# The order of eight units inside a head of a hybrid decode step: state units and gate units in blocks of four

## The chip, the cores and the metric

The kernel runs on one core of a Trainium2 chip. The metric is the device time of one execution in microseconds (us). A core has a matrix engine (TensorE, PE in the profile; its weight loads are PEld), a vector engine (VectorE, DVE), a scalar engine (ScalarE, ACT), a general engine (GpSimd, POOL) and a queue engine (SyncE, SP) that here issues loads and stores. Each engine works through its own list of instructions in order; between engines only semaphores order the work.

## The reference

One layer of a decoder is applied to 272 prompt tokens (16 of them learned) and to 64 tokens of 8 running sequences; all is fp32.

```python
xn = rmsnorm(x, g_mix)
z = xn @ w_in + b_in      # q, k, v, gates i and f, o, u, c, b, ga, gb
h = mlstm(q, k, v, ig, lf)          # four heads of 256; running sequences start from a state C, n, m
# for the running sequences, in each head:
#   num = w_inter * (q @ C) + s @ v        den = w_inter * (q . n) + sum(s)
#   C_new = decay * C + k.T @ (wk * v)
h_a = sigmoid(zo) * h
y_b = zb * causal_conv(zc * zu, w_conv)
merged = sigmoid(zga) * (h_a @ p_a) + sigmoid(zgb) * (y_b @ p_b)
x = x + merged @ w_o
x = x + relu(rmsnorm(x, g_ffn) @ w_up) ** 2 @ w_down
```

The results are the two normalised outputs, the new states C, n, m and the last rows of the convolution.

## The kernel before

**Units.** Every weight matrix is streamed from memory in units of 512 rows by 256 columns (512 KB). A unit passes four steps. SyncE loads it into one of four places of a ring (`raw`, L440; L481 for a unit of the state). ScalarE rounds it to the matrix engine's fast fp32 form, the high part (`split`, L648), VectorE subtracts that from the original, the low part (`split`, L1006). TensorE multiplies: high weights by high activations, high by low and low by high, 24 matmuls of 128x128 by 320 or 336 tokens (`unit` and `blocks`; all matmuls through the helper `product` bear L1549). Four units make one group of 256 columns, accumulated in PSUM; VectorE then evacuates the group with a scale (L1262) and ScalarE adds the bias (`add_bias`, L779 and L782).

**The ring.** TensorE waits at a unit for the semaphore `low_done` (VectorE's half of the split), a split waits for `unit_used` of the unit four positions earlier, and a load for `low_done` of the unit four earlier. Both splitting engines work three positions ahead (`LEAD`): in the list of ScalarE and of VectorE, the step for position p begins with the split of position p + 3, and behind it stands whatever else belongs to position p.

**A head.** A loop over four heads has 24 positions each, whose groups the list `ORDER` gives (L108): 0 to 3 are the units of q, 4 to 7 of k, 8 to 11 of v, 12 to 19 are two kinds of unit mixed, 20 to 23 the output gate. In positions 12 to 19 before: state units (`G_C`; the title of the change calls them units of query times states) and units of group 3, which are those of `zb`, the gate on the convolution's output; "gate units" below. A state unit's weights are pieces of the running states C instead of a weight matrix, and its matmuls are only four, of 512 columns each, all into one bank (`M[2]`): the masked queries times high and low part of the state. `PART` numbers the units within their group, `W0_HEAD` sets at which column of the ring a split begins, and `LAST_C` is the position of the last state unit.

**What hangs on fixed positions.** Other work of the head is tied to positions, not to groups. On TensorE: behind position 13 the transposes of v (`by_token` at L1704 and L1705, and L1755), ten matmuls that wait for the biased v and for `kw_low_ready`; behind position 18 the block that forms numerator, denominator and the prompt's state (L1767 to L1776 and more), which waits for the low part of v, the key weights and C_q. On ScalarE: behind split 14 (position 11) the rounding of key weights (L828 to L831) and then the bias of v, which waits for its evacuation; then split 15 (position 12); split 16 (position 13) and behind it the copies of the transposed v (L836 to L840); at position 17 the copy of the finished state product (C_q, L844). On VectorE: the evacuation of v behind split 14, then split 15 and the low parts of the key weights (L1329 to L1332), split 16 and the low parts of v (L1336, L1339), split 17, split 18.

The lines that tie the transposes and the two kinds of unit to the order, on TensorE:

```python
                    if g == G_C:
                        ...
                        pe.wait_ge(low_done, RING + base + p + 1)
                    ...
                    if p == 13:
                        pe.wait_ge(biased, GH * h + 3)
                        pe.wait_ge(s_kwl, h + 1)
                        by_token(kT)
```

Of the kernel before, what the change touches and what calls it, by code (L numbers as in the profile page):

```python
# [43 lines left out]
def build(nc, x_prompt, x_sample, state_C, state_n, state_m, state_conv, meta, g_mix, w_in, b_in,  # L44
# [49 lines left out]
    NU = D // (P * UK)  # L94
# [10 lines left out]
    UCH = 2 * NU * NMG  # L105

    G_C = 5
    ORDER = [0] * NU + [1] * NU + [2] * NU + [G_C, 3, G_C, 3, G_C, G_C, 3, 3] + [4] * NU  # L108
    W0_HEAD = [0 if g in (1, 2, G_C) else T0 for g in ORDER] + [T0] * LEAD
    PART = [ORDER[:p].count(g) for p, g in enumerate(ORDER)]  # L110
    LAST_C = max(p for p, g in enumerate(ORDER) if g == G_C)

# [9 lines left out]
    with ExitStack() as ctx:  # L122
# [288 lines left out]
        def _(sp):  # L411
# [61 lines left out]
            with sp.Fori(0, H) as h:  # L473
                for p, (g, u) in enumerate(zip(ORDER, PART)):
                    if g != G_C:
# [1071 lines left out]
        def _(pe):  # L1547
# [160 lines left out]
            with pe.Fori(0, H) as h:  # L1708
                for p in range(UH):
                    g, u, base = ORDER[p], PART[p], U_HEAD + UH * h  # L1710
                    if g == G_C:
# [251 lines left out]
```

## Time and profile before

| | |
|---|---|
| median of 3 runs | 1792.91 us (1792.64 to 1793.0) |
| profiled execution | 1792.59 us |
| its span, first to last instruction | 1790.8 us |
| TensorE busy | 1780.1 us (99%) |
| VectorE busy | 949.2 us (53%) |
| ScalarE busy | 707.1 us (39%) |
| granted TensorE clock, mean | 0.999 |
| DMA | 292.86 MB, mean 164 GB/s |

The span is the time from the first to the last instruction of the profiled execution. The engines overlap, so their busy times don't add up. A matmul is shown longer than the distance to the next one, since matmuls are pipelined; the distance between starts tells what one costs. A timeline's row gives the start, the time that the row covers, and in brackets how long the engine was idle before it and what released it. In a timeline, instructions of the same kind that follow one another are merged into one row with their count.

### The profile page before, as it was taken

How to read it: one execution, taken by the hardware profiler on the slowest of the kernel's cores; microseconds unless marked ns; L12 is line 12 of the kernel's file. 1: busy time of each engine (PE TensorE's matmuls, PEld its weight loads, DVE VectorE, ACT ScalarE, POOL GpSimd, SP SyncE). 2: the span in 40 equal slices, each digit the busy share in tenths (PEclk: the TensorE clock that was granted, in tenths of full speed). 3: DMA queues.
4: the chain of work that ended last, by engine and by line, in shares of the span. 5: the costliest groups of instructions: out<-in, count | busy, mean ns of one | idle time of the engine just before them, and what ended most of it. 6: DMA issues, size and time to landing. Idle time of an engine off the chain costs nothing.

```text
span 1790.8 us, 33505 instructions
## 1 busy us (share of the span) xinstructions
PE 1780.1 (99%) x12497; PEld 1773.6 (99%) x12497; DVE 949.2 (53%) x1082; ACT 707.1 (39%) x863; POOL 40.9 (2%) x87
## 2 busy tenths in 40 slices
PE   9999999999999999999999999999999999999998
PEld 8999999999999999999999999999999999999998
DVE  6666657566744444445565544455445544455543
ACT  6345454545533333334443333333333333333443
POOL 2001000000000000000000000000000000000000
PEclk9999999999999999999999999999999999999999
DMA  8546767686655455545445444444444544554452
GB/s 236 153 118 201 189 204 208 197 226 195 184 172 153 146 159 155 149 155 161 152 143 164 157 155 155 154 152 153 157 154 145 162 155 154 153 159 156 141 163 95
DMA packets 293652, 292.86 MB, mean 164 GB/s; under 512 B 10742, under 2 KB 291222, under 8 KB 293608
## 3 DMA queue, kind: packets, MB, share of 16 engines
q1 hardware_dynamic: 282260, 282.12, 51.7%
q10 hardware_dynamic: 11044, 9.81, 1.6%
q8 instruction: 29, 0.48, 0.1%
q0 software_dynamic: 304, 0.34, 0.1%
q14 instruction: 15, 0.12, 0.0%
HBM read 280.05 MB, written 12.17 MB: 163 GB/s over the span
## 4 chain that ended last, share of the span: by engine, by line
PE 99%; DMA 0%; SPq 0%; ACT 0%; ACTq 0%; issue 0%
PE ps L1549 97%; PE ps L1887 0%; DMA raw<-in_w_in_dram 0%; PE ps L1571 0%; PE ps L1705 0%; PE ps L1704 0%; PE ps L1774 0%; PE ps L1776 0%; SPq L417 0%; PE ps L1767 0%; SPq L419 0%; PE ps L1768 0%; PE ps L1770 0%; PE ps L1822 0%; PE ps L1755 0%
## 5 line engine op out<-in xcount | busy, mean ns | idle before, releaser
L1006 DVE TENSOR_TENSOR w_split<-raw,w_split 128x1024 fp32r<-128x1024 f32 x511 | 619.0, 1223 | 552.9 <-ACT w_split L648 549.9
L1549 PE MATMUL ps<-x_high,w_split 128*128 128x320 f32 (+2 forms) x4864 | 807.7, 306 | 0.3 <-ACT w_split L680 0.2
L648 ACT ACTIVATE w_split<-raw 128x1024 fp32r<-128x1024 f32 x511 | 531.7, 1055 | 634.1 <-PE ps L1549 627.2
L1549 PEld LDWEIGHTS ps<-x_high,w_split 128*128 128x128 f32 x4864 | 726.3, 188 | 2.2 <-issue 0.7
L1549 PE MATMUL ps<-x_low,w_split 128*128 128x320 f32 (+2 forms) x2432 | 447.3, 306 | 0.0
L1549 PEld LDWEIGHTS ps<-x_low,w_split 128*128 128x128 f32 x2432 | 375.8, 188 | 0.0
L1549 PE MATMUL ps<-u_high,w_split 128*128 128x320 f32 x2048 | 332.3, 304 | 0.0
L1549 PEld LDWEIGHTS ps<-u_high,w_split 128*128 128x128 f32 x2048 | 302.1, 188 | 0.0
L1549 PE MATMUL ps<-u_low,w_split 128*128 128x320 f32 x1024 | 186.6, 304 | 0.0
L1549 PEld LDWEIGHTS ps<-u_low,w_split 128*128 128x128 f32 x1024 | 156.9, 188 | 0.0
L1549 PE MATMUL ps<-merged_high,w_split 128*128 128x320 f32 x512 | 83.1, 304 | 0.0
L938 ACT ACTIVATE u_high<-u_squared 128x640 f32 (+1 forms) x32 | 23.6, 739 | 137.4 <-DVE u_squared L1475 137.4
L1549 PEld LDWEIGHTS ps<-merged_high,w_split 128*128 128x128 f32 x512 | 75.5, 188 | 0.0
L1549 PE MATMUL ps<-merged_low,w_split 128*128 128x320 f32 x256 | 46.7, 304 | 0.0
L1512 DVE TENSOR_TENSOR x_T<-ps,x_T 128x640 f32 (+1 forms) x31 | 25.6, 825 | 38.4 <-PE ps L1549 38.4
L1470 DVE SCALAR_TENSOR_TENSOR u_relu<-ps,r_bc 128x640 f32<-128x640 f32 x32 | 26.4, 825 | 36.8 <-PE ps L1549 36.8
L1477 DVE TENSOR_TENSOR u_low<-u_squared,u_high 128x640 f32 (+1 forms) x32 | 26.4, 826 | 34.0 <-ACT u_high L938 34.0
L1549 PE MATMUL ps<-y_b_high,w_split 128*128 128x320 f32 x256 | 42.8, 304 | 0.0
L1549 PE MATMUL ps<-h_a_high,w_split 128*128 128x320 f32 x256 | 42.8, 304 | 0.0
L1549 PEld LDWEIGHTS ps<-merged_low,w_split 128*128 128x128 f32 x256 | 39.2, 188 | 0.0
L1549 PEld LDWEIGHTS ps<-y_b_high,w_split 128*128 128x128 f32 x256 | 38.1, 188 | 0.0
L1549 PEld LDWEIGHTS ps<-h_a_high,w_split 128*128 128x128 f32 x256 | 38.1, 188 | 0.0
(306 smaller groups left out, 777.4 us busy)
## 6 DMA issues: line engine op xcount, KB each, us to landing
raw<-in_w_in_dram SPq DMA_DIRECT2D x175, 512.0 KB, 4.0
raw<-in_w_up_dram SPq DMA_DIRECT2D x128, 512.0 KB, 3.8
raw<-in_w_down_dram SPq DMA_DIRECT2D x128, 512.0 KB, 3.4
raw<-in_w_o_dram SPq DMA_DIRECT2D x32, 512.0 KB, 3.9
C_state<-in_state_mlstm_C_dram SPq DMA_DIRECT2D x16, 512.0 KB, 7.1
raw<-in_state_mlstm_C_dram SPq DMA_DIRECT2D x16, 512.0 KB, 4.3
out_dram<-C_state ACTq DMA_DIRECT2D x8, 1024.0 KB, 8.2
raw<-in_p_a_dram SPq DMA_DIRECT2D x16, 512.0 KB, 4.5
```

Source lines behind the costliest of these rows:

```text
L648: a.activation(wh[:, s % RING, :, w0:w0 + GC], raw[:, s % RING], ACT.Copy).then_inc(high_done, 1)
L938: a.activation(uh[:, ds(GB * j, GB), T0:T], uq[:], ACT.Copy).then_inc(s_uh, 1)
L1006: v.tensor_tensor(wl[:, s % RING, :, w0:w0 + GC], raw[:, s % RING], wh[:, s % RING, :, w0:w0 + GC].bitcast(F32), ALU.subtract).then_inc(lo ...
L1470: v.scalar_tensor_tensor(ur[:], ACC[pair][:, :, 0:TO], 0.0, scale_u, ALU.max, ALU.mult) \
L1477: v.tensor_tensor(ul[:, ds(GB * j, GB), T0:T], uq[:], uh[:, ds(GB * j, GB), T0:T].bitcast(F32), ALU.subtract).then_inc(s_ul, 1)
L1512: v.tensor_tensor(x2, ACC[pair][:, :, 0:TO], x2, ALU.add).then_inc(evacuated, 1)
L1549: return pe.matmul(out, lhsT, rhs, start=start, stop=stop)
```

## The change

In `ORDER` the eight positions 12 to 19 change from state, gate, state, gate, state, state, gate, gate to four state units followed by four gate units.

```diff
     G_C = 5
-    ORDER = [0] * NU + [1] * NU + [2] * NU + [G_C, 3, G_C, 3, G_C, G_C, 3, 3] + [4] * NU
+    ORDER = [0] * NU + [1] * NU + [2] * NU + [G_C] * NU + [3] * NU + [4] * NU
     W0_HEAD = [0 if g in (1, 2, G_C) else T0 for g in ORDER] + [T0] * LEAD
     PART = [ORDER[:p].count(g) for p, g in enumerate(ORDER)]
     LAST_C = max(p for p, g in enumerate(ORDER) if g == G_C)
```

All that is tied to a position keeps its position. `LAST_C` becomes 15 instead of 17. SyncE's loads follow the order: four of state pieces, then four of weights, each still behind its wait for `low_done`. The lists of ScalarE and VectorE keep their sequence; only the columns where a split writes and the number in C_q's wait differ.

TensorE's list from position 12 to the first transpose of v, before (`w_split,q_masked` is a state unit; `x_high,w_split` and `x_low,w_split` are a gate unit; in brackets stands what a row waits for):

```order
L1549 MATMUL ps<-w_split,q_masked 128x512 [waits low_done]
L1549 MATMUL ps<-w_split,q_masked 128x512 x3
L1726 REGISTER_ALU
L1619 REGISTER_ALU [waits evacuated]
L1549 MATMUL ps<-x_high,w_split 128x320 [waits low_done]
L1549 MATMUL ps<-x_high,w_split 128x320 x3
L1549 MATMUL ps<-x_low,w_split 128x320 x4
L1549 MATMUL ps<-x_high,w_split 128x320 x8
L1549 MATMUL ps<-x_low,w_split 128x320 x4
L1549 MATMUL ps<-x_high,w_split 128x320 x4
L1751 REGISTER_ALU
L1704 MATMUL ps<-ident,k_T 128x128 [waits kw_low_ready,biased]
```

And the same place now:

```order
L1549 MATMUL ps<-w_split,q_masked 128x512 [waits low_done]
L1549 MATMUL ps<-w_split,q_masked 128x512 x3
L1716 REGISTER_ALU
L1549 MATMUL ps<-w_split,q_masked 128x512 [waits low_done]
L1549 MATMUL ps<-w_split,q_masked 128x512 x3
L1751 REGISTER_ALU
L1704 MATMUL ps<-ident,k_T 128x128 [waits kw_low_ready,biased]
```

Between the end of v (position 11) and the transposes there stand now two state units, eight matmuls, where there were one state unit and one gate unit, 28 matmuls.

TensorE's list from the last two transposes of v on, before (positions 14 and the beginning of 15):

```order
L1755 MATMUL ps<-ident,k_T 80x128 x2
L1716 REGISTER_ALU
L1549 MATMUL ps<-w_split,q_masked 128x512 [waits low_done]
L1549 MATMUL ps<-w_split,q_masked 128x512 x3
L1619 REGISTER_ALU
L1549 MATMUL ps<-x_high,w_split 128x320 [waits low_done]
```

And now (positions 14, 15 and the beginning of 16):

```order
L1755 MATMUL ps<-ident,k_T 80x128 x2
L1716 REGISTER_ALU
L1549 MATMUL ps<-w_split,q_masked 128x512 [waits low_done]
L1549 MATMUL ps<-w_split,q_masked 128x512 x3
L1716 REGISTER_ALU
L1549 MATMUL ps<-w_split,q_masked 128x512 [waits low_done]
L1549 MATMUL ps<-w_split,q_masked 128x512 x3
L1726 REGISTER_ALU
L1619 REGISTER_ALU [waits evacuated]
L1549 MATMUL ps<-x_high,w_split 128x320 [waits low_done]
```

The first gate unit stands at position 16, behind two state units that follow the transposes; all four gate units then follow one another up to position 19.

## Rows read from the trace of the kernel before

**Rows 1.** The page, part 1: busy time (share of the span), instructions.

```profile
PE 1780.1 (99%) x12497; PEld 1773.6 (99%) x12497; DVE 949.2 (53%) x1082; ACT 707.1 (39%) x863; POOL 40.9 (2%) x87
```

**Rows 2.** Busy time by stretch, position 12 to 18: head 0 and head 3.

```profile
core 0: us, PE busy (x) PEld busy (x) DVE busy (x) ACT busy (x) POOL busy (x), PEclk, DMA share, GB/s
179.79:191.44 11.65, 11.65 (x77) 10.94 (x75) 8.06 (x11) 8.81 (x14) 0.00 (x0) 1.00 0.52 148
...
430.83:442.48 11.65, 11.65 (x77) 10.94 (x75) 8.05 (x11) 8.93 (x14) 0.00 (x0) 1.00 0.53 147
```

**Rows 3.** Timeline of PE, head 0: start, time covered, engine, line, operation.

```profile
179.79 1.08 PE L1549 MATMUL ps<-w_split,q_masked 128*128 128x512 f32 x4
180.71 0.75 PE L1549 MATMUL ps<-x_high,w_split 128*128 128x320 f32 x4
...
184.15 0.27 PE L1704 MATMUL ps<-ident,k_T 128*128 128x128 f32 x1
...
185.16 1.18 PE L1549 MATMUL ps<-w_split,q_masked 128*128 128x512 f32 x4
186.18 0.73 PE L1549 MATMUL ps<-x_high,w_split 128*128 128x320 f32 x4
...
189.59 2.02 PE L1549 MATMUL ps<-w_split,q_masked 128*128 128x512 f32 x8
191.44 0.75 PE L1549 MATMUL ps<-x_high,w_split 128*128 128x320 f32 x4
```

**Rows 4.** Timeline of DVE, head 0.

```profile
180.08 0.86 DVE L1262 TENSOR_TENSOR tmp<-ps,r_bc 128x672 f32<-128x672 f32 x1 [1.33 <-PE ps L1549]
183.87 1.23 DVE L1006 TENSOR_TENSOR w_split<-raw,w_split 128x1024 fp32r<-128x1024 f32 x1 [2.94 <-ACT w_split L648]
...
185.54 0.37 DVE L1332 TENSOR_TENSOR key_sums_split<-den,key_sums_split 128x208 fp32r<-128x208 f32 x1
185.82 1.22 DVE L1006 TENSOR_TENSOR w_split<-raw,w_split 128x1024 fp32r<-128x1024 f32 x1
...
188.16 2.35 DVE L1006 TENSOR_TENSOR w_split<-raw,w_split 128x1024 fp32r<-128x1024 f32 x2
```

**Rows 5.** Timeline of ACT, head 0.

```profile
181.08 0.58 ACT L779 ACTIVATE k_T<-tmp,bias_T 128x336 f32<-128x336 f32 x1 [2.60 <-DVE tmp L1262]
...
182.41 0.48 ACT L782 ACTIVATE k_T<-tmp,bias_T 128x240 f32<-128x240 f32 x1
182.80 1.99 ACT L648 ACTIVATE w_split<-raw 128x1024 fp32r<-128x1024 f32 x2
185.44 0.60 ACT L836 ACTIVATE v_high<-ps 128x512 fp32r<-128x512 f32 x1 [0.65 <-PE ps L1755]
```

**Rows 6.** Timeline of DVE, head 3: split 16.

```profile
436.86 1.22 DVE L1006 TENSOR_TENSOR w_split<-raw,w_split 128x1024 fp32r<-128x1024 f32 x1
```

**Rows 7.** Timeline of all engines near the end of the span.

```profile
1776.14 0.49 DVE L1509 TENSOR_TENSOR sq_acc<-sq_acc,tmp 128x320 f32<-128x320 f32 x1 [0.60 <-ACT tmp L975]
...
1776.68 0.74 PEld L1926 LDWEIGHTS ps<-ones,sq_acc 128*128 128x128 f32 x6 [0.29 <-DVE sq_acc L1509]
...
1777.74 0.73 PEld L1931 LDWEIGHTS ps<-ones,tmp 128*128 128x128 f32 x6
1777.84 0.71 PE L1931 MATMUL ps<-ones,tmp 128*128 128x1 f32 x6
```

**Rows 8.** The chain, PE's timeline and the stretch of 12 to 16 us.

```profile
12.42 0.55 issue
...
12.97 1.36 PE L1571 MATMUL ps<-ident,x_tok 128*128 128x128 f32 x12 [1.05 <-ACT x_T L667]
...
12.00:16.00 4.00, 3.03 (x25) 3.06 (x26) 2.14 (x5) 2.63 (x6) 0.00 (x0) 1.00 1.05 284
```

**Rows 9.** Timeline of SP's queue; then the page's DMA issues.

```profile
169.50 6.68 SPq L481 DMA_DIRECT2D raw<-in_state_mlstm_C_dram  x2
...
raw<-in_w_in_dram SPq DMA_DIRECT2D x175, 512.0 KB, 4.0
```

## The prediction

> **What bounds the kernel now.** I read the page first: TensorE is busy 1780.1 of 1790.8 us [rows 1], so whatever makes it wait is added to the time, and work on the other engines costs only where TensorE has to wait for it. Next I read the busy time of the stretch that the change touches, from the start of the unit at position 12 of a head to the start of the one at position 18: in each of the four heads it lasts 11.65 us and TensorE is busy for all 11.65, at a granted clock of 1.00 [rows 2] (its first and last row; there are four). There is no waiting in it that a new order could take away; it can only add some. The question is whether the waits that TensorE passes without stopping are passed with room to spare. For that I set the three timelines of this stretch in head 0 beside each other [rows 3 to 5].
>
> TensorE's own: state unit 0 (position 12) starts at 179.79, the gate unit behind it at 180.71, the ten transposes of v at 184.15, state unit 1 at 185.16, the second gate unit at 186.18, state units 2 and 3 at 189.59, the third gate unit at 191.44 [rows 3]. So a state unit costs 0.92 us (180.71 - 179.79) to 1.02 (186.18 - 185.16), a gate unit 3.44 (184.15 - 180.71) or 3.41 (189.59 - 186.18), the transposes 1.01 (185.16 - 184.15).
>
> The other two engines feed it. When the last v unit (position 11) ends, VectorE evacuates v at 180.08; ScalarE adds the bias from 181.08, its last piece beginning at 182.41 for 0.48, so that v is complete at 182.89; only then, since its queue is in order, come its halves of the weight splits of positions 15 and 16, together 182.80 to 184.79 [rows 5]. VectorE makes its half of split 15 from 183.87 to 185.10, then the low parts of the key weights (the last of them at 185.54), then its half of split 16 from 185.82 to 187.04 [rows 4]. Nothing in this chain behind the end of position 11 waits for TensorE, and TensorE needs three of its results: the biased v for the transposes, split 15 for position 15, split 16 for position 16.
>
> In the old order these were in time: the transposes began at 184.15 against 182.89 (1.26 us to spare), position 15 at 186.18 against 185.10 (1.08), position 16 at 189.59 against 187.04 (2.55). The cover was the gate units: one ahead of the transposes, a second ahead of position 16.
>
> **The change part by part.** No instruction of the arithmetic is added or removed; TensorE gets the same 74 matmuls of the stretch (16 of state units, 48 of two gate units, 10 transposes) in another order. What moves is 2 x 3.4 us of gate work that lay ahead of position 16 to behind it. Walked through in head 0, with a handoff from the releasing instruction to the matmul set at 0.15:
> - Position 12 runs 179.79 to 180.71, position 13 (state unit 1, whose split stands ahead of the evacuation of v on both lists) to 181.63. The transposes then wait for the biased v: 182.89 + 0.15 = 183.04, 1.41 us of idleness. They end at 184.05.
> - Position 14 runs to 185.07. Position 15 wants split 15, ready at 185.10: start 185.25, 0.18 idle, end 186.17.
> - Position 16 (gate unit 0) wants split 16, ready at 187.04: start 187.19, 1.02 idle.
>
> The three waits are not independent prices: the last one alone decides, and it stays at 187.04 however the first two fall. Without any waiting gate unit 0 would start at 191.44 - 3.44 - 3.41 = 184.59. The loss is thus 187.04 - 184.59 = 2.45 us plus the handoff. For the handoff the trace has bounds: VectorE's sq_acc ends at 1776.63 and the weight load starts at 1776.68, 0.05 later; the weight load of 1777.74 has its matmul at 1777.84, 0.10 behind it [rows 7], together 0.15; the longest is the 0.55 of unexplained time that the chain shows ahead of the transposes at 12.97 [rows 8]. A unit restarted behind a wait also loses the overlap of its first weight loads, at most about 0.1. I take 0.25 for both, near the two short rows, and keep 0.05 and 0.55 as ends: 2.70 us a head, between 2.50 and 3.00.
>
> Heads 1 to 3 repeat this: in head 3, position 12 starts at 430.83 [rows 2] and split 16 begins at 436.86 [rows 6], 6.03 later, as in head 0 (185.82 - 179.79). So 4 x 2.70 = 10.8 us.
>
> What lies behind: the next splits. Split 17 begins on VectorE at 188.16 and 18 follows it, 2.35 for both, to 190.51 [rows 4]. ScalarE's copies of v come at 185.44 in the old order because the transposes end at 185.16; now these end at 184.05 and the copies start when split 16 is through, at 184.79, so split 17 is no later. Position 17 starts at about 187.2 + 3.5 = 190.7 and wants 189.4 (half of the pair done); position 18 at 194.1 and wants 190.5. No fourth wait. From position 18 on all is as before, shifted by 2.7, with other engines that wait more; TensorE has no later idleness in the head that could give the time back.
>
> The DMA queue: the positions' loads change their source (state rows for weight rows and back), not their size or the condition of issue, which is that VectorE is done with the position four earlier. The load of position 16 is issued at 169.50 and a weight load takes 4.0 us in the median [rows 9]; its split on ScalarE begins at about 183.8, so 10 us are to spare. The copy of C_q keeps its place behind split 20 on both engines; its wait for the last state unit is now met earlier, which saves nothing, as position 18's block found it ready. POOL's queue is unchanged.
>
> Sum: the profiled execution took 1792.59 us (span 1790.8 and 1.8 outside), 0.3 below the median of the three, 1792.91. 1792.6 + 10.8 = 1803.4; against the median 1803.7. I say 1803.5. Its own range, from 4 x 2.50 and 4 x 3.00 on either basis: 1802.5 to 1805.
>
> **The clock.** The new idle pieces (1.4, 0.2 and 1.0 us within some 7.4 us) could cost more than their length if the clock fell. The trace has one such piece: TensorE stood idle 1.05 us ahead of 12.97, and the granted clock of 12 to 16 us was 1.00 [rows 8]. The Trainium skill ("TensorE: Matmul & The Clock Gate", Part 1) states a rule against this change: "the default state is throttled, and activity releases the throttle", the throttled state being 1.2 GHz. By that rule a head whose idleness counts as inactivity would run its next units at half speed; the trace agrees so far only that 1.05 us of idleness didn't do it. As a rival it is priced below from rows.
>
> **Rivals.**
> 1. The clock falls behind the waits of each head. If one gate unit (3.44) then runs at 1.2 GHz, it takes 3.44 more: 4 x (2.70 + 3.44) = 24.6, so 1817. For it: three idle pieces within 7.4 us, where the trace has one alone. Against it: clock 1.00 behind an idle piece of nearly the same length. Chance 0.03.
> 2. Only the first wait bites: the splits of 15 and 16 come sooner than in the old order, and what remains is 1.41 + 0.15 in each head, 6.2 in all: 1799. For it: the rows show these instructions only while TensorE works, and don't exclude that they are quicker while it rests. Against it: both splits stand behind the same bias on in-order queues, and no row shows these instructions faster. Chance 0.04.
> 3. The ring of four stays behind after position 16: split 17 or 18 or the load for 19 is late too, because three state units in a short time use up what was split ahead. The price would be the overrun of a split pair's slack, 1 to 1.5 us a head: 1807 to 1810. Split 17 has 1.3 us to spare by the numbers above, so something else would have to slip by that much. Chance 0.07.
> 4. Not slower: the state units behind each other hide everything, and save the change between kinds of unit (1.02 alone against 0.92 in a row, at most 0.1 each, 0.4 in all): 1792.5. It decides at 184.59: split 16 would have to be ready there, and it is ready at 187.04, behind 0.86 of evacuation, 1.81 of bias (181.08 to 182.89) and 4.24 (182.80 to 187.04) in which one split of ScalarE, two of VectorE and the key weights' low parts stand one behind the other. For it: ScalarE sits idle 2.60 us ahead of the bias [rows 5], so the work as such would fit. Against it: the order on ScalarE is not changed. Chance 0.05; with it goes 0.01 for a gain by a cause that I don't see.
>
> **How the numbers follow.** The forecast has the remaining 0.80. The predicted time is its 1803.5. The range of 8 in 10 takes its ends, and some way toward rivals 2 and 3 for durations that shift a little: 1801 to 1806.5. A measurement here tells about 0.2% (3.6 us) from no change, so slower begins at 1796.5: forecast and rivals 1 to 3 are slower, 0.94; rival 4 is within the bound, 0.05; faster 0.01.
>
> **What would show it.** In the changed profile TensorE's busy time of the stretch (position 12 to 18) stays near 11.65 while the stretch lasts about 14.35 in every head; the waits of TensorE gain four of some 1.4 us ahead of the transposes at L1704, released by ScalarE's L782, and eight at L1549 released by VectorE's split at L1006, four of about 0.2 and four of about 1.0. Position 16 starts about 7.4 us behind position 12 in each head. The granted clock stays at 1.00. The prediction is wrong if the transposes begin at once behind state unit 1, if position 16 starts without a wait, or if further waits appear behind position 17.

## The result, and the profile after

The changed kernel takes 1803.62 us (median of 4 runs, 1803.23 to 1804.24) against 1792.88 for the kernel before, measured beside it: 10.7 us more, a ratio of 1.0061 with a 95% interval of 1.0049 to 1.0073. The forecast was 1803.5. The page of its profiled execution (1804.24 us) answers to [rows 1] with the same number of matmuls and 2.7 us more of TensorE's busy time, while the span grew by 11.7:

```profile
span 1802.5 us, 33501 instructions
...
PE 1782.8 (99%) x12497; PEld 1772.2 (98%) x12497; DVE 949.1 (53%) x1082; ACT 706.7 (39%) x863; POOL 41.1 (2%) x87
```

Most of the rest is waiting. What TensorE waited for in the changed kernel (total, times, longest):

```profile
PE ps L1704 <- ACT k_T L782: 4.5, 4, 1.1
PE ps L1549 <- DVE w_split L1006: 3.0, 4, 0.7
...
PE ps L1571 <- DMA x_tok<-in_meta_tokens_dram: 0.9, 1, 0.9
```

The first two rows are new and come once a head: the transposes of v behind ScalarE's bias, and the first gate unit behind VectorE's split. The third belongs to the loading of tokens at the beginning, where the waits differ from execution to execution: in this one 0.89 us of the longer span was there before the first head reached position 12 (180.68, against 179.79 in [rows 3]).

Head 0 of the changed kernel, to be laid beside [rows 3 to 5]. TensorE's timeline, then that of its weight loads:

```profile
180.68 2.02 PE L1549 MATMUL ps<-w_split,q_masked 128*128 128x512 f32 x8
183.84 0.33 PE L1704 MATMUL ps<-ident,k_T 128*128 128x128 f32 x1 [1.14 <-ACT k_T L782]
...
184.90 2.33 PE L1549 MATMUL ps<-w_split,q_masked 128*128 128x512 f32 x8
187.99 0.86 PE L1549 MATMUL ps<-x_high,w_split 128*128 128x320 f32 x4 [0.75 <-DVE w_split L1006]
188.68 0.74 PE L1549 MATMUL ps<-x_low,w_split 128*128 128x320 f32 x4
...
198.54 0.28 PE L1767 MATMUL ps<-key_weights_high,v_high 128*128 128x256 f32 x1
```

```profile
186.04 0.76 PEld L1549 LDWEIGHTS ps<-w_split,q_masked 128*128 128x128 f32 x4 [0.40 <-DVE w_split L1006]
187.98 0.59 PEld L1549 LDWEIGHTS ps<-x_high,w_split 128*128 128x128 f32 x4 [1.18 <-DVE w_split L1006]
```

ScalarE's last piece of the bias, and VectorE's list:

```profile
183.30 0.48 ACT L782 ACTIVATE k_T<-tmp,bias_T 128x240 f32<-128x240 f32 x1
```

```profile
180.97 0.86 DVE L1262 TENSOR_TENSOR tmp<-ps,r_bc 128x672 f32<-128x672 f32 x1 [1.33 <-PE ps L1549]
184.76 1.23 DVE L1006 TENSOR_TENSOR w_split<-raw,w_split 128x1024 fp32r<-128x1024 f32 x1 [2.93 <-ACT w_split L648]
...
186.71 1.22 DVE L1006 TENSOR_TENSOR w_split<-raw,w_split 128x1024 fp32r<-128x1024 f32 x1
...
189.05 3.49 DVE L1006 TENSOR_TENSOR w_split<-raw,w_split 128x1024 fp32r<-128x1024 f32 x3
```

Read each wait as a pair. The bias is complete at 183.78 and the transposes start at 183.84. Split 15 is complete at 185.99 and the weight load of position 15 starts at 186.04. Split 16 is complete at 187.93 and that of position 16 starts at 187.98. VectorE's own list is what it was, moved by 0.89: it starts split 16 5.74 us behind the evacuation (186.71 - 180.97), as before (185.82 - 180.08 in [rows 4]). What the profile shows for use below, in us behind the start of position 12: v is biased at 3.10, the splits are ready at 5.31 (15), 7.25 (16), 9.6 (17) and 10.7 (18).

In the kernel before, the gate unit at position 18 started at 191.44 [rows 3]; its second kind of matmul and the block behind it began here:

```profile
192.02 0.74 PE L1549 MATMUL ps<-x_low,w_split 128*128 128x320 f32 x4
...
194.87 0.28 PE L1767 MATMUL ps<-key_weights_high,v_high 128*128 128x256 f32 x1
```

From position 12 to that block it took 15.08 us before, in each of the four heads, and 17.86 now (198.54 - 180.68). The four heads of the changed kernel; behind the length stands TensorE's busy time, and the granted clock is third from the end:

```profile
180.68:198.54 17.86, 15.98 (x100) 14.27 (x99) 11.41 (x14) 10.64 (x16) 0.00 (x0) 1.00 0.69 206
267.10:284.96 17.86, 15.98 (x101) 14.27 (x99) 11.41 (x14) 10.64 (x16) 0.00 (x0) 1.00 0.69 204
353.51:371.17 17.66, 15.78 (x101) 14.07 (x100) 11.42 (x14) 10.65 (x16) 0.00 (x0) 1.00 0.70 204
439.75:457.61 17.86, 15.98 (x100) 14.27 (x99) 11.41 (x14) 10.65 (x16) 0.00 (x0) 1.00 0.69 204
```

That is 2.78, 2.78, 2.58 and 2.78 more, 10.9 in all; it accounts for the measured 10.7. Of 2.78 us the profile shows 1.88 as idle (17.86 - 15.98); the other 0.90 lies in rows that count as busy, and the part on the prediction says where.

### The profile page after: what moved, and what is told of

Same layout as the page of the kernel before. It is cut to its first block, busy times and chain, and to the rows that moved or that the text cites. A ratio compares the mean times of both kernels' runs of the same rounds, so it can differ in the third digit from the quotient of the medians.

```text
span 1802.5 us, 33501 instructions
## 1 busy us (share of the span) xinstructions
PE 1782.8 (99%) x12497; PEld 1772.2 (98%) x12497; DVE 949.1 (53%) x1082; ACT 706.7 (39%) x863; POOL 41.1 (2%) x87
## 4 chain that ended last, share of the span: by engine, by line
PE 97%; ACT 1%; DVE 1%; DMA 0%; SPq 0%; issue 0%; ACTq 0%; DVEq 0%
PE ps L1549 96%; ACT w_split L648 0%; DMA raw<-in_w_in_dram 0%; PE ps L1887 0%; DVE w_split L1006 0%; PE ps L1571 0%; DVE tmp L1262 0%; ACT k_T L782 0%; PE ps L1774 0%; ACT k_T L779 0%; PE ps L1705 0%; PE ps L1704 0%; PE ps L1776 0%; DVE key_weights_low L1329 0%; SPq L417 0%
```

## The experiments

Four theories are told apart. A: a position starts at the later of its turn (when TensorE is through with the work ahead of it) and the end of its split, and the split of position 16 sets the loss. B: the wait for the biased v is the loss. C: each gate unit that leaves the front costs its share, whatever the splits do. D: a block of state units costs by itself.

| kernel | median us | runs | ratio to before (95%) |
|---|---|---|---|
| changed kernel | 1803.62 | 4 | 1.0061 (1.0049 to 1.0073) |
| transposes behind 14 | 1804.05 | 5 | 1.0060 (1.0046 to 1.0074) |
| one gate unit ahead | 1799.11 | 6 | 1.0033 (1.0021 to 1.0045) |
| the same, pair swapped | 1793.54 | 11 | 1.0003 (0.9994 to 1.0012) |
| key lows behind split 16 | 1799.98 | 5 | 1.0039 (1.0025 to 1.0053) |
| changed + extra instruction | 1806.22 | 5 | 1.0076 (1.0063 to 1.0090) |
| before + extra instruction | 1792.65 | 11 | 1.0000 (0.9991 to 1.0009) |
| block order, chain reordered | 1793.36 | 11 | 1.0004 (0.9995 to 1.0013) |

The kernel before stood at 1792.96 beside the first four experiments and at 1792.73 beside the last three.

**Transposes behind position 14.** On TensorE, in the changed kernel:

```diff
-                    if p == 13:
+                    if p == 14:
                         pe.wait_ge(biased, GH * h + 3)
```

> The changed kernel with the transposes of v behind position 14 instead of 13 on TensorE; nothing else. Theory A (the split of position 16 alone sets the loss): in the changed kernel position 16 starts 7.31 us behind position 12 (187.99 against 180.68), just behind VectorE's split of 16 (ends 187.93). Moving the transposes does not touch that split, so the wait at the transposes falls by one state unit (0.92, from 1.14 to about 0.2), the waits behind it grow by as much, position 16 still starts at 7.31, and the time stays at 1803.6 (1802.6 to 1804.6). Theory B (the wait for the biased v is the loss, the later ones are leftovers): 4 x 0.92 = 3.7 us less, 1799.9.

TensorE's timeline in head 1:

```profile
266.56 2.95 PE L1549 MATMUL ps<-w_split,q_masked 128*128 128x512 f32 x12
269.72 0.33 PE L1704 MATMUL ps<-ident,k_T 128*128 128x128 f32 x1 [0.21 <-ACT k_T L782]
...
271.93 1.20 PE L1549 MATMUL ps<-w_split,q_masked 128*128 128x512 f32 x4 [0.90 <-DVE w_split L1006]
273.87 1.43 PE L1549 MATMUL ps<-x_high,w_split 128*128 128x320 f32 x4 [0.75 <-DVE w_split L1006]
275.10 1.27 PE L1549 MATMUL ps<-x_low,w_split 128*128 128x320 f32 x4
```

The wait at the transposes fell from 1.14 to 0.21, a wait of 0.90 came up at position 15, and position 16 starts 7.31 behind position 12, as in the changed kernel. The time did not fall: the five runs lie between 1803.23 and 1804.96, where B expected 1799.9. B is refuted: 0.93 of the first wait's 1.14 us can be had back and buys nothing.

The last two rows show something else: four matmuls of the gate unit take 1.23 us (275.10 - 273.87) where the changed kernel's take 0.69. The granted clock (before the DMA share and the GB/s) says why:

```profile
272.00:274.00 2.00, 1.25 (x5) 0.73 (x5) 2.00 (x5) 2.00 (x6) 0.00 (x0) 0.98 0.35 71
274.00:276.00 2.00, 2.00 (x8) 2.00 (x9) 2.00 (x3) 1.28 (x3) 0.00 (x0) 0.50 0.94 257
276.00:278.00 2.00, 2.00 (x11) 2.00 (x10) 2.00 (x3) 0.82 (x1) 0.00 (x0) 0.67 0.81 231
```

Behind the three waits the clock was granted at half, 1.2 GHz, and was whole again by 278. This head took 19.26 us to the block behind 18 where the other three took 17.65 to 17.86. That is the mechanism of the prediction's first rival, at 1.4 to 1.6 us instead of 3.44, and in one head of four. The rule of the Trainium skill that was weighed there ("TensorE: Matmul & The Clock Gate", Part 1) says that without activity the engine is throttled to 1.2 GHz. The trace agrees in so far as the half clock follows idleness; how much idleness it takes is not shown, since waits of 1.14 and 0.75 us left the clock at 1.00 in the changed kernel.

**One gate unit ahead, and the pair swapped.** Two orders between the old and the new:

```diff
-    ORDER = [0] * NU + [1] * NU + [2] * NU + [G_C] * NU + [3] * NU + [4] * NU
+    ORDER = [0] * NU + [1] * NU + [2] * NU + [G_C, 3, G_C, G_C, G_C, 3, 3, 3] + [4] * NU
```

```diff
-    ORDER = [0] * NU + [1] * NU + [2] * NU + [G_C, 3, G_C, G_C, G_C, 3, 3, 3] + [4] * NU
+    ORDER = [0] * NU + [1] * NU + [2] * NU + [G_C, 3, G_C, G_C, 3, G_C, 3, 3] + [4] * NU
```

> Positions 12 to 19 as state, gate, state, state, state, gate, gate, gate: the changed order with one gate unit back at position 13, so that the biased v is in time. Theory A, in its general form: each position starts at the later of its turn and the end of its split, and the splits' ends behind the start of position 12 are, in the changed kernel's profile, 5.31 for 15, 7.25 for 16, 9.55 for 17 and 10.7 for 18. Turns here: position 16 at 0.92 + 3.44 + 1.01 + 1.02 + 0.92 = 7.31, no wait; position 17 at 8.23 against 9.55 + 0.06: 1.38 us lost in each head, so about 1792.9 + 5.5 = 1798.4 (1797 to 1799.5), with one new wait a head, at the gate unit of position 17. Theory B: no loss, 1792.9. Theory C (each gate unit that leaves the front costs half of the loss, whatever the splits do): 1792.9 + 5.4 = 1798.3, but with waits at positions 15 or 16.

> Positions 12 to 19 as state, gate, state, state, gate, state, gate, gate: the kernel of the run before with positions 16 and 17 swapped. Theory A: position 16 (now a gate unit) has its turn at 7.31 and its split is ready at 7.25 + 0.06; position 17 has its turn at 10.75 against 9.6: no wait, the time is that of the kernel before, 1792.9 (1792 to 1794). Theory C, by which the count of gate units ahead of the transposes or of position 16 decides (one, as in the run before): 1798.3 as there. Theory B: 1792.9.

The first lost 6.2 us where A said 5.5, and has the one wait that A names, at the gate unit of position 17, once a head. TensorE's timeline and VectorE's splits 17 to 19 in its head 1:

```profile
270.64 3.14 PE L1549 MATMUL ps<-w_split,q_masked 128*128 128x512 f32 x12
274.92 0.86 PE L1549 MATMUL ps<-x_high,w_split 128*128 128x320 f32 x4 [1.13 <-DVE w_split L1006]
```

```profile
273.65 3.49 DVE L1006 TENSOR_TENSOR w_split<-raw,w_split 128x1024 fp32r<-128x1024 f32 x3
```

Position 17 starts 9.64 behind position 12 (265.28), where A put it at 9.61. The second order has the same count of gate units ahead of the transposes and of position 16; only positions 16 and 17 are exchanged. Its time is that of the kernel before within the measurement, and no wait inside a head is left in the list of TensorE's matmuls, which is only

```profile
PE ps L1557 <- POOL ident L542: 1.6, 1, 1.6
PE ps L1571 <- DMA x_tok<-in_meta_tokens_dram: 0.6, 2, 0.3
```

It has no room to spare, though: the weight loads of position 16 still wait for its split, here in head 0,

```profile
187.35 0.59 PEld L1549 LDWEIGHTS ps<-x_high,w_split 128*128 128x128 f32 x4 [0.26 <-DVE w_split L1006]
```

and each head takes 15.29 us where it took 15.08. Four times that is 0.8 us, of which the medians show 0.6 (1793.54 - 1792.96), within their interval.

C is refuted, and so is B once more, which had both at 1792.9.

**Key weights' low parts behind split 16.** On VectorE, in the changed kernel:

```diff
-                    if p == 12:
+                    if p == 13:
                         dve.wait_ge(s_eh, h + 1)
```

> The changed kernel with VectorE's three low parts of the key weights and sums (0.80 us from the end of split 15 to the start of split 16) behind split 16 instead of ahead of it. Theory A: split 16 ends 0.80 earlier, position 16 starts at about 6.5 instead of 7.31, and split 17 keeps its end, so the loss falls by 0.80 a head: 1803.6 - 3.2 = 1800.4 (1799.6 to 1801.4). The wait at position 16 falls from 0.75 to about 0. Theory B (the biased v) and theory D (the order as such, through loads or the ring): nothing changes, 1803.6.

VectorE makes both splits in a row, and position 16 follows them (head 1; position 12 starts at 265.61):

```profile
269.68 2.36 DVE L1006 TENSOR_TENSOR w_split<-raw,w_split 128x1024 fp32r<-128x1024 f32 x2 [2.93 <-ACT w_split L648]
```

```profile
268.76 0.33 PE L1704 MATMUL ps<-ident,k_T 128*128 128x128 f32 x1 [1.13 <-ACT k_T L782]
...
269.82 2.33 PE L1549 MATMUL ps<-w_split,q_masked 128*128 128x512 f32 x8
272.10 0.86 PE L1549 MATMUL ps<-x_high,w_split 128*128 128x320 f32 x4
```

Position 16 starts at 6.49 instead of 7.31, and the kernel is 3.6 us faster than the changed one (A: 3.2), although the wait at the transposes is what it was. In the profiles three heads instead of one ran their gate units at the quicker of two paces (see the end), 0.2 a head, which fits the 0.4 beyond A. The list of the matmuls shows no wait at position 16 any more, but its weight load does:

```profile
272.10 0.59 PEld L1549 LDWEIGHTS ps<-x_high,w_split 128*128 128x128 f32 x4 [0.38 <-DVE w_split L1006]
```

Split 16 is complete at 272.04 (269.68 + 2.36), and the load starts 0.06 later. So what remains lost, 7.0 us, is still set by the end of split 16: 6.49 against a turn of 4.80 (184.59 - 179.79 in the prediction) is 1.69 a head. Behind the transposes alone position 16 could have started at 6.0, by an estimate (3.15 and the prediction's 1.01 + 2 x 0.92).

**An extra instruction, in the changed kernel and in the one before.** Ahead of the key weights' low parts on VectorE, with a result that nobody reads:

```diff
+        extra_sum = tile(ctx, "extra_sum", [P, P])
...
                     if p == 12:
+                        dve.wait_ge(s_extra, 1 + h)
+                        v.reciprocal(extra_sum[:], ones[:]).then_inc(s_extra, 1)
```

> The changed kernel with one more instruction on VectorE between split 15 and split 16 of each head: a reciprocal of 128x128, whose result nobody reads. By the reciprocal of 128x320 (2.15 us) it is estimated at 0.9. Theory A: split 16 ends 0.9 later and position 16 starts 0.9 later: 1803.6 + 3.6 = 1807.2 (1806 to 1808.5). Theory D (the order as such): VectorE is idle about half of the head, 1803.6.

> The kernel before with the same extra reciprocal at the same place. Theory A: split 16 is ready 2.55 us ahead of its turn there, split 17 and 18 with similar room, so 0.9 us of delay costs nothing: 1792.9 (1792 to 1794). If VectorE's work as such were on the path, 1796.5.

The instruction and its effect in head 0 of the changed kernel with it:

```profile
184.10 1.23 DVE L1008 TENSOR_TENSOR w_split<-raw,w_split 128x1024 fp32r<-128x1024 f32 x1 [2.93 <-ACT w_split L650]
185.25 0.95 DVE L1331 RECIPROCAL extra_sum<-ones 128x128 f32<-128x128 f32 x1
...
186.85 1.22 DVE L1008 TENSOR_TENSOR w_split<-raw,w_split 128x1024 fp32r<-128x1024 f32 x1
```

```profile
188.12 0.85 PE L1553 MATMUL ps<-x_high,w_split 128*128 128x320 f32 x4 [1.54 <-DVE w_split L1008]
```

The idleness ahead of position 16 grew from 0.75 to 1.54, 0.79 a head, and the time by 2.6 us instead of the expected 3.6: the instruction put 2.75 us between the starts of split 15 and 16 where there were 1.95, a delay of 0.80 and not 0.9, and the three gate units behind it took 10.35 us instead of 10.55 (see the end). The same instruction in the kernel before costs nothing that can be measured. One and the same 0.95 us of VectorE is free in one order and paid in the other: the split of position 16 is on the path only there. D, which expected nothing of it, is refuted for this part.

**The block order with the chain cut.** The changed order, but ScalarE's bias of v behind split 16, the key weights' low parts behind split 16, the transposes behind position 16, and the copies and low parts of v behind split 18:

```diff
@@ ScalarE, behind split 14 @@
-                        add_bias(2, kT, BV)
                     if p == 13:
+                        add_bias(2, kT, BV)
+                    if p == 15:
                         act.wait_ge(s_vtr, h + 1)
@@ VectorE, key weights' low parts @@
-                    if p == 12:
+                    if p == 13:
@@ VectorE, low parts of v @@
-                    if p == 13:
+                    if p == 15:
@@ TensorE, transposes of v @@
-                    if p == 13:
+                    if p == 16:
```

> The changed order (four state units, then four gate units) with the chain behind the end of v cut: ScalarE adds the bias of v behind split 16 instead of ahead of split 15, VectorE makes the key weights' low parts behind split 16, the transposes of v stand behind position 16, and ScalarE's copies and VectorE's low parts of v behind split 18. Theory A, from durations of the changed profile: split 16 ends about 3.7 us behind the start of position 12, whose turn for position 16 is then 3.7 (four state units without the transposes), and later splits are in time: loss at most 0.3 a head, 1793 to 1794.5. Theory D (a block of state units costs by itself, through the loads, the ring or the matmuls' own rate): at least half of the loss stays, 1798 or more.

In its head 1 the four state units run in a row and the gate unit follows at once; VectorE's two splits of 15 and 16 stand directly behind the evacuation:

```profile
263.94 3.87 PE L1550 MATMUL ps<-w_split,q_masked 128*128 128x512 f32 x16
267.65 0.85 PE L1550 MATMUL ps<-x_high,w_split 128*128 128x320 f32 x4
```

```profile
264.23 0.86 DVE L1263 TENSOR_TENSOR tmp<-ps,r_bc 128x672 f32<-128x672 f32 x1 [1.33 <-PE ps L1550]
265.24 2.36 DVE L1007 TENSOR_TENSOR w_split<-raw,w_split 128x1024 fp32r<-128x1024 f32 x2
```

With that the block order takes 1793.36 us, no different from the kernel before within the measurement (a head takes 15.17 to 15.21 us instead of 15.08). D is refuted: four state units in a row cost nothing when their feeders are in time. No order tried beats the kernel before; its TensorE had no wait in a head to give back.

**The clock once more.** The first experiment and the changed kernel were profiled again.

> The kernel with the transposes behind position 14 once more, for one profile. In its first profile the granted clock fell to 0.50 in one of four heads behind the waits (274 to 276 us) and that head took 1.4 us longer than the others. If this belongs to the place of the waits, the same head falls again, or most heads do; if it hangs on where the waits meet something that runs by itself, another head falls, or none, and the four heads' times from position 12 to the block behind 18 are 17.65 to 17.86 but for it.

> The changed kernel once more, for one profile. The first had a granted clock of 1.00 in all four heads and 17.86, 17.86, 17.66 and 17.86 us from position 12 to the block behind 18. By theory A position 16 starts at 7.30 to 7.31 in all heads again. Whether a head's gate units go at 145 or 142 ns a matmul (the 0.2 us between 17.86 and 17.66) may fall otherwise; a clock below 1.00 in a head would show that the changed kernel can pay the fall too, 1.4 us for a head.

The first took 1804.61 us, the changed kernel 1803.32. In the first the clock fell again, but in head 2 instead of head 1, which took 19.23 us against 17.61 to 17.88 of the others:

```profile
360.00:362.00 2.00, 2.00 (x9) 2.00 (x9) 2.00 (x4) 1.36 (x3) 0.00 (x0) 0.52 0.92 263
362.00:364.00 2.00, 2.00 (x11) 2.00 (x10) 2.00 (x3) 0.67 (x1) 0.00 (x0) 0.63 0.77 218
```

In the changed kernel it stayed at 1.00 in all heads of both profiles, eight in all; position 16 started at 7.30 in each of the four of the second. The fall does not belong to a fixed head: the same order with the same waits has it in one head and not in the next. What decides it is not shown, and two profiles of each kernel don't settle how often it comes, nor that the changed kernel never pays it.

## Why the prediction was right

- **What bounds it.** Right. TensorE had no wait in the heads before, and the time by which the order holds it up there (10.9 us) comes back whole in the measured 10.7; nothing was regained later.
- **The chain behind the end of v.** Right: VectorE's list did not move by a hundredth, and the experiments show from both sides that the end of split 16 is what counts (0.80 earlier: 3.6 us less; 0.80 later: 2.6 us more; and an order in which it is in time: nothing lost).
- **The waits.** Their starts came as worked out: transposes at 3.16 behind position 12 (3.25 predicted), position 16 at 7.31 (7.40). The idleness shown is 1.14 and 0.75, not 1.41 and 1.02, since the page counts from the end of the matmul ahead, which lies 0.2 to 0.3 behind the point where its successor could have started. The third wait, at position 15, is not in TensorE's list at all; it shows only in the weight loads (0.40 ahead of 186.04). What the page hides of the three waits, 0.2 to 0.3 each, and 0.27 of the gate units (next point) make up the 0.90 us that counted as busy.
- **2.45 us plus 0.25 a head.** The sum was near (2.70 against 2.58 to 2.78), its small term partly by luck. The handoff was 0.06, not 0.15. The restart cost what was set for it: the first four matmuls behind the wait take 0.69 us (188.68 - 187.99) where those of position 18 took 0.58 before (192.02 - 191.44). What made up for the handoff was not foreseen: in three heads of four the gate units went at a slower pace (see the end), and the three of them up to the block took 10.55 us, against 10.36 in head 2, which had the wait but not the pace, and 10.28 before.
- **No fourth wait.** Right, and with the room that was worked out: split 17 was 1.3 us ahead of its turn in the changed kernel. It is the bound as soon as one gate unit goes back to the front.
- **Rivals.** The second and the fourth had position 16 in time; it was not. The third did not occur. The first, the clock, did not occur in two profiles of the changed kernel, but did with the idleness split into three pieces a little closer together. Its chance of 0.03 rested on one idle piece of 1.05 us in [rows 8]; that was thin evidence for several pieces in a row.

## What to carry to other kernels

When one engine is never idle, a reordering is judged by a table of two columns: the turn of each step on that engine, and the time at which its inputs are ready. The loss is the largest overrun, not the sum of the waits, so a wait that is taken away ahead of the largest one buys nothing. Units that are short on the busy engine but cost the feeders (the engines that prepare its inputs) as much as long ones (here 0.92 us against 3.4, with the same splits) should be spread among the long ones, above all behind a point where the feeders have other work; or the feeders' work for the next units is put ahead of what only later steps need.

## What the runs showed of the hardware that was not expected

- Three short waits within 4.4 us (0.21, 0.90 and 0.75 of idleness) were followed by half clock in one head of four, in each of two profiles, while 1.14 and 0.75, with the transposes and two state units between, gave none in eight heads, nor did 1.14 and 1.54 in the four heads with the extra instruction. None of the three was longer than a wait that had no effect.
- Gate units of identical matmuls go at two paces at the same granted clock of 1.00: behind the wait in heads 0, 1 and 3 of the first profile eight matmuls take 1.16 us, in head 2 and in the kernel before 1.13 to 1.14. The pace holds up to the next kind of work. In its second profile the same kernel had it in head 3 alone (17.65, 17.67, 17.65, 17.86), and the kernel with the pair swapped has it at position 18, where the list of its matmuls shows no wait in the head and its weight loads only the 0.26 us at position 16. It makes 0.2 us a head here; its cause is open.
- A finished VectorE instruction releases a waiting weight load in 0.05 us (185.99 to 186.04, 187.93 to 187.98), and the matmul starts 0.01 behind it at position 16.
